# Queries of the second block's attention, computed with the weights stationary so that they come out turned

## What was changed

`aq` is computed with its roles exchanged. A tile of 128 weight columns is stationary and the rows of x move, so that the result has the query features on partitions: it comes out turned. `xt_hi` and `xt_lo` are now the halves of one tensor `xt_both`, so one matmul with a high weight tile moves both, 512 columns (two pieces of 256): the first half of a bank collects high by high, the second half high weight by low x. A second matmul with the low weight tile moves the 256 columns of `xt_hi` and adds to the first half of the bank. ScalarE copies the second half of each bank to `B["qT"]` (`low_halves`), and VectorE adds the first half to it (`halves_added`), which gives the bank back. The units of `aq` are now 8 `kt` tiles by 256 columns, and there are four chunks of one unit each in place of two chunks of two. The pairs are 1, 0, 1, 0. The row factor belongs to partitions no longer; it is applied with the scores, and the 1/8 moves to the copy of the keys.

```diff
-    [("rqkT", 4), ("decay", 4), ("qkT", 5), ("scores00", 4), ...
+    [("rqkT", 4), ("decay", 4), ("kT", 1), ("scores00", 4), ...
-    [("rqk", (0, 1)), ("akv", (0,)), ("aq", (1, 0)), ("rv", (1, 0)), ...
+    [("rqk", (0, 1)), ("akv", (0,)), ("aq", (1, 0, 1, 0)), ("rv", (1, 0)), ...
@@ SP: loads
-                chunks("w_in_2", 5648, 2)
+                for c in range(4):
+                    load(next(at), whole("w_in_2", l, 0, 5648 + 256 * c, 256, 8))
@@ TensorE
+            def project_turned(block, l, name, i, pos):
+
+                pair, n = count("chunks", block, l, name, i)
+                slot, nu = unit_count(pos)
+                pe.wait_ge(unit_split[slot], nu + 1)
+                for j in range(2):
+                    pe.wait_ge(chunk_read[pair], n * 2 - 1 + j)
+                    tiles = [slice(kt * 256 + j * P, kt * 256 + (j + 1) * P) for kt in range(kd)]
+                    for kt in range(kd):
+                        nc.tensor.matmul(acc[2 * pair + j][:, :], w_hi[:, slot, tiles[kt]], xt_both[:, :, kt, :],
+                                         start=kt == 0, stop=False)
+                    for kt in range(kd):
+                        last = nc.tensor.matmul(acc[2 * pair + j][:, 0:2 * P], w_lo[:, pos % RAWS, tiles[kt]],
+                                                xt_hi[:, kt, :], start=False, stop=kt == kd - 1)
+                    last.then_inc(unit_used[slot], 1)
-                chunk("aq", 0, 6)
-                chunk("aq", 1, 8)
+                for c in range(4):
+                    project_turned(1, l, "aq", c, m + 6 + c)
...
-                for c in range(2):
+                both("rv", 1, 0, 12)
+                pe.wait_ge(rows_ready, events(1, l, ROWS, 2))
+                transposed("kT", B["kk"].rearrange("p r g n -> p r (g n)"), 2)
+                both("rv", 1, 1, 12)
+                for c in (2, 3):
                     pair, n = chunk_count(1, l, "aq", c)
                     pe.wait_ge(chunk_read[pair], n)
-                transposed("qkT", B["q"], 8)
-                both("rv", 1, 0, 12)
-                pe.wait_ge(rows_ready, events(1, l, ROWS, 2))
-                transposed("qkT", B["kk"].rearrange("p r g n -> p r (g n)"), 2, 4)
-                both("rv", 1, 1, 12)
-                for i in range(5):
-                    turned(1, l, "qkT", i)
+                turned(1, l, "kT", 0)
@@ ScalarE
-                through(8)
-                rows("aq", 0, 7, B["q"])
+                def low_halves(c):
+
+                    pair, _ = count("chunks", 1, l, "aq", c)
+                    for j in range(2):
+                        slot, n = used_count(m + 6 + c, j)
+                        act.wait_ge(unit_used[slot], n)
+                        nc.scalar.copy(B["qT"][:, 2 * c + j, :], acc[2 * pair + j][:, 2 * P:4 * P]).then_inc(low_taken, 1)
+
+                through(9)
+                low_halves(0)
                 through(10)
-                rows("aq", 1, 9, B["q"])
+                low_halves(1)
+                through(11)
+                low_halves(2)
                 for i in range(4):
                     copy_bank(1, l, "rqkT", i, R["qT"][:, 2 * i:2 * i + 2, :])
+                low_halves(3)
                 through(13)
                 rows("rv", 0, 11, R["v"])
-                for i in range(4):
-                    copy_bank(1, l, "qkT", i, B["qT"][:, 2 * i:2 * i + 2, :])
                 through(14)
-                copy_bank(1, l, "qkT", 4, B["kT"])
+                bank, n = count("work", 1, l, "kT")
+                act.wait_ge(work_filled[bank], n)
+                nc.scalar.activation(B["kT"], work[bank][:, :].rearrange("p (t n) -> p t n", t=2), ACT.Copy,
+                                     scale=64 ** -0.5).then_inc(work_read[bank], 1)
@@ VectorE: scores
-                        piece, work[bank][:, :].rearrange("p (s n) -> p s n", s=2)[:, :, 0:cols], 64 ** -0.5,
+                        piece, work[bank][:, :].rearrange("p (s n) -> p s n", s=2)[:, :, 0:cols], by,
@@ VectorE: after L2182
+                def halves_added(c):
+
+                    pair, _ = count("chunks", 1, l, "aq", c)
+                    for j in range(2):
+                        dve.wait_ge(low_taken, 8 * l + 2 * c + j + 1)
+                        tt(B["qT"][:, 2 * c + j, :], acc[2 * pair + j][:, 0:2 * P], B["qT"][:, 2 * c + j, :], ALU.add) \
+                            .then_inc(chunk_read[pair], 1)
+
+                halves_added(0)
+                through(10)
+                halves_added(1)
                 through(11)
+                halves_added(2)
                 bank, n = count("work", 1, l, "rqkT", 3)
                 dve.wait_ge(work_filled[bank], n)
                 place_k(B["kk"], lambda r: B["k"][:, r, :]).then_inc(rows_ready, 1)
+                halves_added(3)
                 through(12)
```

More of the change, by code:

```diff
@@ L57 @@
      ("turn_y", 4)],
-    [("rqkT", 4), ("decay", 4), ("qkT", 5), ("scores00", 4), ("ret", 4), ("probsT00", 4), ("scores01", 4), ("turn_r", 4),
+    [("rqkT", 4), ("decay", 4), ("kT", 1), ("scores00", 4), ("ret", 4), ("probsT00", 4), ("scores01", 4), ("turn_r", 4),
      ("probsT01", 4), ("scores10", 4), ("scores11", 4), ("probsT10", 4), ("probsT11", 4),
@@ L145, in build @@
         h = sb("h", [P, 2, dm])
-        xt_hi = sb("xt_hi", [P, kd, 2 * P], F32R)
-        xt_lo = sb("xt_lo", [P, kd, 2 * P], F32R)
+        xt_both = sb("xt_both", [P, 2, kd, 2 * P], F32R)
+        xt_hi, xt_lo = (xt_both[:, i, :, :] for i in range(2))
         yt_hi = sb("yt_hi", [P, kd, 2 * P], F32R)
@@ L220, in places @@
             return view(at, 2, 2 * P if r else P)
-        B = dict(q=view(11776, 2, dm), oT=view(11776, 4, 2 * P), k=view(13824, 2, P), v=view(14080, 2, P),
-                 kk=view(2048, 2, 2, P), kT=view(3072, 2, 2 * P), qT=view(8192, 8, 2 * P), gate=view(9728, 2, dm), e=places)
+        B = dict(oT=view(11776, 4, 2 * P), k=view(13824, 2, P), v=view(14080, 2, P),
+                 kk=view(2048, 2, 2, P), kT=view(3072, 2, 2 * P), qT=view(11776, 8, 2 * P), gate=view(9728, 2, dm), e=places)
         S = dict(rows=view(2048, 2, 1536), padded=view(5120, 12, 2 * P + 3), z=view(2048, 2, dm), cb=view(4096, 2, 3 * P),
@@ L274, in build @@
         probs_scaled = sem("probs_scaled")
+        low_taken = sem("low_taken")
         qk_turned = sem("qk_turned")
@@ L1993, in place_k, with mask_scores @@
                 return last
-            def mask_scores(block, l, g, r, e, by_head, sink):
+            def mask_scores(block, l, g, r, e, by_head, sink, by):
                 cols = P * key_tiles(block, r)
@@ L2049, in mask @@
                     mask_scores(0, l, 0, r, A["e"], lambda r, hp: band[:, r, :].unsqueeze(1).broadcast_to([P, 2, 256]),
-                                row[:, 0:8])
+                                row[:, 0:8], 64 ** -0.5)
                 def turn_q():
@@ L2198, in mask @@
                     mask_scores(1, l, g, r, B["e"], lambda r, hs: rel_bias[:, 8 * g:8 * g + 8, (0 if r else P):2 * P][:, hs, :],
-                                row[:, 48 + 8 * g:56 + 8 * g])
+                                row[:, 48 + 8 * g:56 + 8 * g], rs[:, r:r + 1])
                 mask(0, 0)
```

## What the kernel has to compute

```python
h = rmsnorm(x, mix_pre_g[l])                       # 256 x 1024
(z, xbc, dt_raw, rq, rk, rv, rg, aq, ak, av, gate) = jnp.split(h @ w_in[l], offsets, axis=-1)
y_ssd = ssd_mixer(z, xbc, dt_raw, ...)
y_ret = retention_mixer(rq, rk, rv, rg, ...)
y_att = swa_sink_attention(aq, ak, av, attn_sinks[l], band_bias, band_mask)
```

## Baseline

| | |
|---|---|
| Median of 3 runs | 2449.23 us (2449.08 to 2450.24) |
| Time of the profiled execution | 2449.07 us |
| Its span, first to last instruction | 2447.0 us |
| TensorE matmuls busy | 2435.7 us, 100% of the span |
| VectorE busy | 1896.2 us, 77% |
| ScalarE busy | 1276.6 us, 52% |
| GpSimd busy | 107.0 us, 4% |
| DMA, mean rate | 189 GB/s |

### Its profile

One profiled execution on the slowest core, in us unless ns is written; L12 is line 12 of the kernel. 1 busy time (PEld: TensorE's weight loads), 2 busy tenths in 40 slices (PEclk: granted clock), 3 DMA queues, 4 the chain that ended last, 5 costly groups with the idle time before them and its releaser, 6 DMA issues.

```text
span 2447.0 us, 30198 instructions
## 1 busy us (share of the span) xinstructions
PE 2435.7 (100%) x11570; PEld 2022.4 (83%) x11570; DVE 1896.2 (77%) x2991; ACT 1276.6 (52%) x1675; POOL 107.0 (4%) x128
## 2 busy tenths in 40 slices
PE   9999999999999999999999999999999999999999
PEld 7888888888888888888888888888888888888887
DVE  8777878878878787887657687877877666597876
ACT  5445654454456544544566665544544567564543
POOL 0000000000000000000100020000000100020000
PEclk9999999999999999999999999999999999999999
DMA  7775455556754565666654564665656644555663
GB/s 255 235 232 179 155 189 190 193 187 195 241 174 155 181 197 190 212 224 211 195 172 138 181 207 155 191 195 182 208 189 209 196 155 153 178 195 164 199 197 121
DMA packets 311534, 463.32 MB, mean 189 GB/s; under 512 B 18576, under 2 KB 208352, under 8 KB 311136
## 3 DMA queue, kind: packets, MB, share of 16 engines
q1 hardware_dynamic: 307424, 452.90, 56.9%
q10 hardware_dynamic: 3968, 8.49, 1.2%
HBM read 457.11 MB, written 4.23 MB: 189 GB/s over the span
## 4 chain that ended last, share of the span: by engine, by line
PE 99%; DMA 0%; ACT 0%; DVE 0%; SPq 0%; DVEq 0%; issue 0%; ACTq 0%
PE acc L701 54%; PE work L701 39%; PE work L708 1%; PE work L906 1%; PE acc L943 1%; PE work L924 1%; PE work L736 1%; PE acc L1193 0%; PE work L1092 0%; PE acc L736 0%; DMA raw<-ffn_w_dram 0%; PE acc L1192 0%; PE work L980 0%; PE work L785 0%; PE work L1160 0%; PE work L1053 0%
## 5 line engine op out<-in xcount | busy, mean ns | idle before, releaser
L1754 DVE TENSOR_TENSOR w_lo<-raw,w_hi 128x2048 fp32r<-128x2048 f32 (+1 forms) x416 | 947.9, 2284 | 307.7 <-ACT w_hi L1240 304.3
L1240 ACT CAST w_hi<-raw 128x2048 fp32r<-128x2048 f32 (+1 forms) x416 | 787.8, 1903 | 292.0 <-PE acc L701 108.2
L701 PE MATMUL work<-w_hi,xt_hi 128*128 128x512 f32 x1408 | 548.8, 390 | 3.1 <-DVE xt_lo L1785 3.1
L701 PE MATMUL work<-w_hi,xt_lo 128*128 128x512 f32 x1408 | 547.9, 389 | 0.0
L701 PE MATMUL work<-w_lo,xt_hi 128*128 128x512 f32 x1408 | 547.8, 389 | 0.0
L701 PE MATMUL acc<-w_hi,yt_hi 128*128 128x512 f32 x1088 | 428.7, 394 | 0.0
L701 PE MATMUL acc<-w_hi,yt_lo 128*128 128x512 f32 x1088 | 424.0, 390 | 0.0
L701 PE MATMUL acc<-w_lo,yt_hi 128*128 128x512 f32 x1088 | 423.5, 389 | 0.0
L1923 DVE STREAM_TRANSPOSE field<-field 32x128 f32<-32x128 f32 x1280 | 387.6, 303 | 19.1
L701 PE MATMUL acc<-w_hi,xt_hi 128*128 128x512 f32 (+2 forms) x864 | 335.6, 388 | 0.0
L701 PE MATMUL acc<-w_hi,xt_lo 128*128 128x512 f32 (+2 forms) x864 | 330.3, 382 | 0.0
(11 more groups left out here) (190 smaller groups left out, 1669.6 us busy)
## 6 DMA issues: line engine op xcount, KB each, us to landing
raw<-ffn_w_dram SPq DMA_DIRECT2D x262, 512.0 KB, 4.5
raw<-w_in_dram SPq DMA_DIRECT2D x208, 512.0 KB, 4.5
raw<-w_ffn_in_dram SPq DMA_DIRECT2D x176, 512.0 KB, 4.7
raw<-w_ffn_out_dram SPq DMA_DIRECT2D x88, 512.0 KB, 4.3
raw<-w_branch_dram SPq DMA_DIRECT2D x48, 512.0 KB, 4.4
raw<-w_out_dram SPq DMA_DIRECT2D x32, 512.0 KB, 4.4
bias<-b_gate_dram SPq DMA_DIRECT2D x10, 512.0 KB, 5.9
raw<-w_branch_pool_dram SPq DMA_DIRECT2D x8, 512.0 KB, 4.2
```

Source lines behind the costliest of these rows:

```text
L701: last = nc.tensor.matmul(out, x[:, kt, k], y, start=start and n == 0, stop=stop and n == 2)
L1240: nc.scalar.copy(w_hi[:, slot, 0:n], raw[:, at, 0:n]).then_inc(hi_split[slot], 1)
L1754: nc.vector.tensor_tensor(w_lo[:, at, 0:n], raw[:, at, 0:n], w_hi[:, slot, 0:n].bitcast(F32), ALU.subtract).then_inc(unit_split[slot], 1)
```

## Forecast, written ahead of the run

TensorE's matmuls were taken to bound the kernel. Per layer 2.98 (wait) + 0.40 (matmuls) - 1.75 (transposes) = +1.63 us, for two layers +3.3, took 2449.07 to 2452.3 us; range 2446.2 to 2455.5.

## Measured

About level: a run takes 0.21% more time than it did.

The changed kernel takes 2454.36 us, the median of 12 runs, against 2449.18 us for the kernel before in the same session (12 runs): a ratio of 1.0021, 95% interval 1.0014 to 1.0028. It is slower by 5.2 us. The two kernels differ in another way as well: the 12 runs of the kernel before lie between 2449.00 and 2450.24, those of the changed one between 2452.53 and 2457.11. The forecast was 2452.3, its range 2446.2 to 2455.5, and the chance given to "slower by over 0.2%" was 17%. So the time lies in the range, 2.1 us above the forecast, but the change came out just on the other side of 0.2%, where 80% had stood on "within".

What follows compares the result with a forecast made beforehand.

Steps and rivals of the forecast that it cites:

- within: Whole kernel: a time not told from no change, less than about 0.2% (4.9 us) away; chance 80%.
- TensorE bounds, and the change can only take instructions off it: Whole kernel: TensorE's matmuls cover the span, and it never waits in the mixers, so no wait could be removed.
- the transposes' term: Behind `aq`: the 16 transposes of the queries go, removing 1.75 us per layer, priced by distances between starts.
- The 128 matmuls: New `aq`: 64 matmuls of 512 columns and 64 of 256 take 22.23 us, 0.40 us more per layer.
- the 0.8 us that was kept as a bound: `aq`'s 512-column matmuls: most that moving two pieces could add per layer; taken as nothing, kept for the range.
- The new wait: Before chunk 2 of `aq`: TensorE waits for VectorE's addition to give back pair 1, 2.98 us per layer.
- What is late next: Behind the first wait: chunk 3 needs chunk 1's additions, with 2.8 us of cover; all later waits put at nothing.
- rival 2: Behind the stall in `aq`: the clock drops to 1.2 GHz, costing 2.4 us per layer, 2457.1 us; chance 8%.
- The forecast's own bounds: Forecast time: 2451.1 to 2453.9 us, from the two-piece operand's cost and errors in the latency and one distance.
- rival 3: Chunk 3 of `aq`: a late split of unit 10 makes it wait too, 2456.7 us, with half 2454.5; chance 9%.

Runs made afterwards that it cites:

- Experiment 7: The kernel before, with 4 of the 16 transposes of the queries per layer left, so queries not computed in full: 2446.59 us.
- Experiment 1: The changed kernel with chunk 0's additions moved up behind the splits of units 7 and 8, and ScalarE's copies ahead of its cast of unit 9: 2447.36 us.
- experiment 6: The changed kernel with three useless VectorE operations of 128x1024 ahead of chunk 0's additions: 2463.39 us, 5 runs.
- experiment 2: The kernel of Experiment 1 with TensorE made to wait ahead of chunk 2 for something chunk 2 doesn't need: 2454.98 us.
- experiment 3: The changed kernel with 48 matmuls of 128x128 on zeros ahead of chunk 2, so that TensorE works while it would wait: 2452.40 us.
- experiment 4: The changed kernel with chunk 0's additions directly behind the rotary embedding, ahead of the split of unit 9: 2447.66 us.
- experiment 5: The kernel of experiment 4 with one useless VectorE operation of 128x1024 ahead of chunk 0's additions: 2449.99 us.
- experiment 8: The kernel of Experiment 1 with chunk 1's additions also moved ahead of the split of unit 10: 2447.00 us.

## Afterwards

### Why the prediction was right, and where it fell short

**TensorE bounds, and the change can only take instructions off it.** Right. Experiment 7 measured the transposes' term by itself: 0.107 us each against 0.104 in its expectation. The traces say the same of the whole term: from the first transpose behind `aq` to the turning of the keys it took 22.52 us before (1239.27 to 1261.79) and takes 20.73 in the changed kernel (1245.57 to 1266.30), 1.79 less for the 1.75 forecast. The reading by distances was the right one. The first transposes of the keys, before and after:

```profile
1261.79 0.60 PE L708 MATMUL work<-ident,field 128*128 128x128 f32 x4
1266.30 0.60 PE L710 MATMUL work<-ident,field 128*128 128x128 f32 x4
```

Taken as the price of each in a row, the 275 ns in the Trainium skill (TensorE: Matmul & The Clock Gate, Part 4: PE-mode transpose) would have made experiment 7 take 2442.6; as a duration it agrees with the rows.

**The 128 matmuls.** Forecast 22.23 us, measured eight halves of 2.79, or 22.3. The 512-column matmuls that move two pieces take 0.230 us (1.84 for eight), the 256-column ones 0.119. So the two pieces cost 0.1 to 0.2 us of the 0.8 that was kept as a bound.

**The new wait.** Its place, its cause and its length were as forecast: resumption at 1231.56 for 1231.45, 2.92 us with the restart for 2.98. The clock aside, the sum was right: the run with the wait filled gave 2452.4 for 2452.3. Experiment 1 shows that the wait is a matter of the place of two VectorE instructions (and of the two ScalarE copies that they need), not of VectorE's load.

**The waits behind it.** The step "What is late next" gave chunk 3 a cover of 2.8 us, and no list of waits has an entry there in the changed kernel. But the cover came from the delay itself: without the first wait, in experiment 1, chunk 3 comes 2.7 us earlier (1234.48, where the kernel with the wait filled has 1237.16) and is 0.11 us late.

**The step that fell short** is the treatment of rival 2, "The clock falls behind the stall". Its mechanism was named and its point of decision left open, but it was given 8%, and a price that was paid in full or not at all. The runs show neither. The fall comes with this wait in some executions only, and at different prices in the two layers of one execution (2.7 and 1.5 us); it cost nothing in the run of 2452.5 and 4.7 us in that of 2457.1, and 2.0 in the median (2454.4 less 2452.4). The price for both layers, 4.8 us, was well sized as a maximum; experiment 6, where each run paid, gives 4.2 in the median, though its slowest run lies 6.5 above the waits alone. What stood in the profile and was read as a reassurance, the clock of 1.00 behind a wait of 2.15 us at the start, was of a wait that was shorter by a fifth (2.15 for 2.68). The changed kernel has this wait at its start as well (2.1), again with a clock of 1.00 behind it; at 2.68 both layers lost. The rule of the Trainium skill (TensorE: Matmul & The Clock Gate, Part 1), that idle gaps bring the clock back to 1.2 GHz, is borne out by the 0.50 behind the wait here and in the run with twice the wait; the 1.00 behind 2.9 us in experiment 2 shows that at this length it is no certainty.

**Why the number is in the range all the same.** Partly luck. The forecast's own bounds were 2451.1 to 2453.9, and 2454.4 lies above them. The range reached to 2455.5 for half of rival 3, a second wait, which did not come; the fall of the clock, which did, was left out of it.

That the wait decides and not the work is shown by experiments 2 and 3 together. What stays open is what makes the clock fall in one execution and not in the next behind the same wait; no run told these apart. Experiments 1 to 4 ran on one chip and 5 to 8 on another, with the same time for the kernel before; a wait of 2.7 us was not tried on the second, nor one of 1.3 on the first.

### What to carry to other kernels

When a bank goes round faster than before, look at which instruction gives it back and what is queued ahead of it on its engine: here 1.8 of the 2.7 us that were to be saved are kept when two additions stand in front of half an embedding and a split (experiment 1), and 2.2 when two more stand in front of the next split (experiment 8), both at the edge of what the runs can tell from nothing. On an engine that is busy throughout, cost a new wait not only at its length: behind 2.7 us of standing still up to 2.7 more were lost to the clock. Filling a wait that can't be removed with dummy matmuls bought back the clock and the steadiness, but not the wait.

### What the runs showed that was not expected

- A wait of TensorE of 1.3 us left the clock alone in 11 runs (2449.92 to 2450.51), one of 2.7 to 2.9 let it fall in a part of the executions (2452.53 to 2457.46 over 23 runs), one of 6.1 showed its cost in each of 5.
- A wait of 1.6 to 2.15 us at the program's start left the clock at 1.00 behind it in all ten profiles.
- In the two profiles with falls, one fall cost 2.7 and 1.5 us with a wait of 2.7, and 1.9 and 2.7 with a wait of 6.1. The lower level began inside the wait in three of these four falls and 0.3 us after its end in the fourth.
- 48 matmuls of 128x128 bf16 took 2.83 us in the middle of dense work (1228.67 to 1231.50), 59 ns each, against 100 ns each at the program's start. That the start ran at the lower level is inferred from this; the profile lists a clock of 1.00 there too (0 to 6 us).
- The scatter of the times is itself a sign: the kernels without long waits spread over 0.3 to 1.8 us (2.4 in experiment 8, by one run), the changed one over 4.6 and experiment 2 over 4.3.
